# The low part of x: from GpSimd after the router's scores to VectorE ahead of its sum, with two buffers exchanged

**Profiler page.** One profiled execution on the slowest core, in us unless ns is written; L12 is line 12 of the kernel. 1 busy time (PEld: TensorE's weight loads), 2 busy tenths in 40 slices (PEclk: granted clock), 3 DMA queues, 4 the chain that ended last, 5 costly groups with the idle time before them and its releaser, 6 DMA issues.

```text
span 1318.9 us, 15305 instructions
## 1 busy us (share of the span) xinstructions
PE 1218.6 (92%) x5942; PEld 616.1 (47%) x5942; DVE 415.6 (32%) x1090; ACT 265.6 (20%) x478; POOL 10.0 (1%) x13
## 2 busy tenths in 40 slices
PE   7999999998997895998999998999998996977998
PEld 6864454444443442444544554444453452433443
DVE  4755233232222121224411234333222222321242
ACT  1512121211111120112312412121121221111121
POOL 0001000000000000000000001000000000000000
PEclk9999999999999897998999999999998998998999
DMA  9945599999999999999342334999999999999950
GB/s 370 422 180 239 208 427 424 421 423 424 429 423 425 425 426 427 424 421 420 153 192 96 125 127 179 413 421 422 424 426 427 424 424 425 426 426 424 425 228 32
DMA packets 46441, 461.57 MB, mean 350 GB/s; under 512 B 5281, under 2 KB 5538, under 8 KB 7202
## 3 DMA queue, kind: packets, MB, share of 16 engines
q1 hardware_dynamic: 45072, 454.98, 82.6%
q10 hardware_dynamic: 1298, 5.62, 1.1%
HBM read 459.53 MB, written 1.05 MB: 349 GB/s over the span
## 4 chain that ended last, share of the span: by engine, by line
PE 83%; DMA 9%; issue 3%; DVE 2%; DVEq 1%; ACT 1%; SPq 0%; ACTq 0%
PE ps L401 80%; DMA weights<-in_experts 8%; PE ps L478 1%; PE ps L617 1%; PE ps L623 1%; DMA lnp<-in_rows 1%; DVEq L1332 1%; DMA weights<-in_win 1%; DVE scratch L1177 0%; ACT scratch L812 0%; DVE gtmp L1172 0%; PE ps L751 0%; DVE scratch L1169 0%; ACT y_hi L812 0%; DVE y_lo L1295 0%
## 5 line engine op out<-in xcount | busy, mean ns | idle before, releaser
L401 PE MATMUL ps<-weights,scratch 128*64 128x512 f32 (+2 forms) x3232 | 676.0, 609 | 68.6 <-issue 35.3
L401 PEld LDWEIGHTS ps<-weights,scratch 128*64 128x64 f32 (+2 forms) x3232 | 216.5, 135 | 473.8 <-issue 462.9
L812 ACT ACTIVATE scratch<-ps 128x512 f32<-128x512 f32 (+2 forms) x196 | 101.1, 518 | 553.1 <-PE ps L401 547.5
L401 PE MATMUL ps<-weights,xT 128*128 128x512 f32 x320 | 140.3, 593 | 0.0
L1295 DVE SCALAR_TENSOR_TENSOR y_lo<-ps,slot_weight,y_hi 128x512 fp32r<-128x512 f32 x112 | 84.1, 751 | 158.0 <-ACT y_hi L812 158.0
L812 ACT ACTIVATE y_hi<-ps,slot_weight 128x512 fp32r<-128x512 f32 x112 | 77.0, 687 | 247.7 <-PE ps L401 247.7
L1285 DVE TENSOR_TENSOR scratch<-scratch,ps 128x256 f32<-128x256 f32 x56 | 23.6, 421 | 312.6 <-ACT scratch L812 312.6
L401 PE MATMUL ps<-onehot,x_hi 128*128 128x256 f32 x480 | 100.0, 290 | 0.0
L401 PE MATMUL ps<-onehot,x_lo 128*128 128x256 f32 x480 | 96.4, 282 | 0.0
L401 PEld LDWEIGHTS ps<-weights,xT 128*128 128x128 f32 x320 | 60.1, 191 | 70.9 <-issue 70.9
L401 PEld LDWEIGHTS ps<-onehot,x_hi 128*128 128x128 f32 x480 | 75.8, 189 | 26.1 <-issue 23.7
(11 more groups left out here) (162 smaller groups left out, 601.3 us busy)
## 6 DMA issues: line engine op xcount, KB each, us to landing
weights<-in_experts SPq DMA_DIRECT2D x128, 2048.0 KB, 23.0
weights<-in_experts SPq DMA_DIRECT2D x128, 1024.0 KB, 24.0
weights<-in_pgate SPq DMA_DIRECT2D x8, 1024.0 KB, 23.8
weights<-in_wkv SPq DMA_DIRECT2D x8, 1024.0 KB, 24.3
weights<-in_win SPq DMA_DIRECT2D x7, 1024.0 KB, 20.5
weights<-in_shared SPq DMA_DIRECT2D x6, 1024.0 KB, 17.4
weights<-in_wout SPq DMA_DIRECT2D x4, 1024.0 KB, 27.8
lnp<-in_rows ACTq DMA_DIRECT2D x4, 1024.0 KB, 5.7
```

The lines of the kernel that those rows point to most:

```text
L401: return nc.tensor.matmul(out, lhsT, rhs, start=first, stop=last, skip_group_check=shared_bank)
L812: return nc.scalar.activation(out, in_, f, **kw)
```

**Timings so far.**

| what | value |
| --- | --- |
| time, median of 3 runs | 1326.23 us (1325.14 to 1329.3) |
| the profiled execution | 1320.67 us, its span 1318.9 us |
| mean granted TensorE clock | 0.973 of full speed |
| TensorE matmul busy | 1218.6 us (92%) |
| VectorE busy | 415.6 us (32%) |
| ScalarE busy | 265.6 us (20%) |
| GpSimd busy | 10.0 us (1%), 13 instructions |
| DMA from 165 to 300 us | 423 GB/s, TensorE busy 135.0 of 135 us |
| DMA from 450 to 600 us | 424 GB/s, TensorE busy 133.6 of 150 us |

**Computes.**

```python
def reference(x, p, ln_g, ln_b, ...):
    for i in range(DEPTH):                       # DEPTH = 2
        mix = rglru_block(...) if i < N_A_LAYERS else moba_attention(...)
        x = layer_norm(DN_ALPHA * x + mix, ln_g[i, 0], ln_b[i, 0])
        ffn = moe_ffn(x, router_w[i], router_b[i], exp_w_gate[i], ...)
        x = layer_norm(DN_ALPHA * x + ffn, ln_g[i, 1], ln_b[i, 1])
        x = x + (p[i] @ ple_w[i]) * jax.nn.sigmoid(x @ ple_gate_w[i])

def moe_ffn(x, router_w, router_b, w_gate, w_up, w_down, s_gate, s_up, s_down):
    scores = jax.nn.sigmoid(xt @ router_w)
    choice = scores + router_b
    grp_score = lax.top_k(choice.reshape(N, 8, 8), 2)[0].sum(-1)
    # the best 4 of 8 groups, and in them the best 8 experts of a token
    ...
    def step(acc, blk):
        xs = xt[tok]
        hdn = jax.nn.silu(xs @ w_gate[e]) * (xs @ w_up[e])
        return acc.at[tok].add((hdn @ w_down[e]) * wt[:, None]), None
    ...
    shared = (jax.nn.silu(xt @ s_gate) * (xt @ s_up)) @ s_down
```

**Change tried.** The copy of a token tile to x_hi is made by ScalarE right after that tile's transposes are copied, ahead of the router's two sigmoids. The subtraction for x_lo is issued by VectorE before it waits for the scores; GpSimd's two instructions per layer go. x_hi now lies in z and x_lo in lnp. In layer 0 the first copy also waits for the mixer's last product, which reads z; x_lo waits until the whole first normalization has read lnp.

```diff
--- before.py
+++ after.py
@@ -145,8 +145,8 @@
             n = int(np.prod(shape[1:]))
             at[0] += n
             return split(name, shape, scratch_at + (at[0] - n) * 4)
-        x_hi = split("x_hi", [P, TC, D], lnp_at)
-        x_lo = split("x_lo", [P, TC, D], z_at)
+        x_hi = split("x_hi", [P, TC, D], z_at)
+        x_lo = split("x_lo", [P, TC, D], lnp_at)
         xg = cut(KC * 2 * P).rearrange("p (k s) -> p k s", k=KC)
         oh = cut_split("onehot", [P, TC, 2 * P])
         ohw = cut(TC * P).rearrange("p (c s) -> p c s", c=TC)
@@ -867,16 +867,21 @@
                       ).then_inc(S("xT_out"), 1)
 
             def moe(L):
+                def rounded(c):
+                    act.wait_ge(S("x1_out"), 4 * L + 2 * c + 2)
+                    if c == 0 and L == 0:
+                        act.wait_ge(S("mix_mm"), 2 * TC)
+                    a(x_hi[:, c, :], x_res[:, c, :], ACT.Copy).then_inc(S("x_hi"), 1)
+
                 deviation(3 * L, 0)
                 copy_xT(3 * L, 0, 4)
+                rounded(0)
                 deviation(3 * L, 1)
                 copy_xT(3 * L, 1, 6)
+                rounded(1)
                 for c in range(TC):
                     act.wait_ge(S("logit_mm"), 2 * L + c + 1)
                     a(score[:, c, :], PS[:, 4 + 2 * c, 0:NE], ACT.Sigmoid).then_inc(S("scored"), 1)
-                act.wait_ge(S("x1_out"), 4 * L + 2 * TC)
-                for c in range(TC):
-                    a(x_hi[:, c, :], x_res[:, c, :], ACT.Copy).then_inc(S("x_hi"), 1)
                 for c in range(TC):
                     act.wait_ge(S("shared_gu_mm"), 2 * L + c + 1)
                     a((sg, hh)[c], PS[:, 5 + 2 * c, 0:DE], ACT.Silu).then_inc(S("shared_silu"), 1)
@@ -1046,15 +1051,6 @@
             pool.wait_ge(S("pads0"), 4)
             nc.gpsimd.memset(ovs[:, 2:4], 0.0).then_inc(zero_ok, 1)
 
-            def moe(L):
-                for c in range(TC):
-                    pool.wait_ge(S("x_hi"), 2 * L + c + 1)
-                    nc.gpsimd.tensor_tensor(x_lo[:, c, :], x_res[:, c, :], x_hi[:, c, :].bitcast(F32), ALU.subtract
-                                            ).then_inc(S("x_lo"), 1)
-
-            moe(0)
-            moe(1)
-
 
         @block.vector
         def _(dve):
@@ -1161,6 +1157,13 @@
                         dve.wait_ge(S("mix_mm"), 4 * L + 2 * c + h + 1)
                         residual(c, h, mix_bank(L, c, h), (mixed, z)[L])
                     norm(3 * L, 2 * L, c, "x1_out", (mixed, z)[L])
+
+                for c in range(TC):
+                    dve.wait_ge(S("x_hi"), 2 * L + c + 1)
+                    if c == 0:
+                        dve.wait_ge(S("x1_out"), 4 * L + 2 * TC)
+                    v.tensor_tensor(x_lo[:, c, :], x_res[:, c, :], x_hi[:, c, :].bitcast(F32), ALU.subtract
+                                    ).then_inc(S("x_lo"), 1)
 
                 dve.wait_ge(S("scored"), 2 * L + TC)
                 step(v.tensor_tensor(choice, score, rb[:, L, :].unsqueeze(1).broadcast_to([P, TC, NE]), ALU.add))
```

**After the run.** Run time stayed within half a per cent, down by 0.49%.

The changed kernel takes 1319.1 us (median of 18 runs, 1317.44 to 1322.95) against 1326.12 us before (18 runs, 1319.14 to 1329.3). The ratio is 0.9951 with a 95% interval of 0.9938 to 0.9964, so the change takes off 6.5 us (4.8 to 8.2); the two medians as they stand differ by 7.0. The old times spread over 10 us, the new ones over 5.5.

The account below looks back on a forecast made before the run. The prediction took TensorE to be bounded by VectorE's routing chain where the change acts. Two layers of 2.3 us each take off 4.6 us (0.35%) from 1326.12 us, giving 1321.6 us, range 1319.0 to 1325.5.

Parts of the forecast that it names:

- GpSimd holds VectorE up, and without it two steps fall from 1.84 and 2.31 us to about 0.2: In VectorE's routing chain, two tiny steps beside GpSimd's subtractions fall to about 0.2 us; the chain ends 3.7 us earlier.
- What is added fits into idle time: Ahead of the router's scores, copies (1.99 us), table load (1.28 us) and VectorE's subtraction (about 1.2 us) end in time.
- TensorE gains 1.04 and 1.29 us, 2.3 us in a layer: In routing, TensorE's waits for selb (1.04 us) and for the shared hidden tile (1.29 us) go: 2.3 us a layer.
- The gain stays behind the stage: Behind routing, the experts' saturated DMA weight stream starts as much earlier, so the 2.3 us in a layer stays.
- The clock stood only among the risks: Slower, chance 0.04: new table loads or a worse TensorE clock outside DMA-bound stages cost more than the gain, some 1330 us.

**Why the prediction was right, and where it was short.**

The main cause of the measured 6.5 us is GpSimd's two subtractions per layer: beside them VectorE's routing steps with two inputs stand still, and TensorE waits for the end of that chain. With the subtractions given back to GpSimd, but run before the scores, the kernel gained the same (ratio 0.9949); started with the scores they left a gain of only 0.15% (ratio 0.9985, which its interval doesn't tell from 1); doubled they cost 0.7%. The time falls in two ways, through the waits themselves and through TensorE's clock behind them.

- **GpSimd holds VectorE up, and without it two steps fall from 1.84 and 2.31 us to about 0.2.** Right: 0.19 and 0.22 us. The Trainium skill, page "SBUF — State Buffer", section "Who interferes with whom", says that a VectorE instruction with two SBUF inputs contends with a GpSimd instruction that reads SBUF, and that whoever is second waits for the whole instruction. The traces agree: steps with two inputs took 2.31 to 2.38 us beside subtractions of about 2.35 us, and the maxima with one input kept their 1.19 us.
- **What is added fits into idle time.** Right: the copies, the table load and VectorE's subtraction (1.23 us, forecast 1.2) end before the scores are needed, with 0.32 and 0.85 us to spare, and the stretch of TensorE's work ahead of the stage lasts 18.18 us with and without them.
- **TensorE gains 1.04 and 1.29 us, 2.3 us in a layer.** The right mechanism, mis-sized: the stage between the gate and up product and the end of the shared expert fell from 16.11 to 13.43 us in both layers, 2.68 each, 5.4 in all instead of 4.6. The sum of the two waits leaves out that TensorE, when it doesn't stop, starts the next work before the end of the last one shows. The ranking product starts 0.19 us before the end of gate and up, where it used to start 1.01 us after it, which is 1.20 us instead of 1.04; the transposes of the hidden tile start 0.26 us after the ranking instead of 1.72, which is 1.46 instead of 1.29.
- **The gain stays behind the stage.** Right for the first 180 us, not shown for the whole. From the shared expert's end, the first stretch of the experts takes 179.65 us (within 0.02) in every trace, so the stream of weights is shifted. Further on, single traces differ by 1 to 3 us, also for the same kernel (503.1 and 505.3 us for the part behind layer 1's routing in two traces of before), so the span of one trace against another hides a gain of this size: 1318.9 against 1317.9. Of the 2.1 us between those two traces of before, 1.6 come from another fall of the clock, behind a wait of 2 us near the end of layer 1's experts.
- **The clock stood only among the risks.** This is the term that was missing. In a second trace of the kernel before, TensorE's granted clock fell from 1.00 to 0.50 at the end of the second wait, and the shared expert's down product took 6.46 us instead of 3.70; the two stages lost 3.02 and 1.70 us by it. In the changed kernel TensorE has no such gap, and both stages stayed at 1.00, in its trace and in that of the kernel with GpSimd's subtractions run early. With one product whose result nothing uses put into each wait of the kernel before and nothing else changed, the kernel took 0.25% less, 3.3 us (ratio 0.9975, 0.9955 to 0.9994). The Trainium skill, page "TensorE: Matmul & The Clock Gate", Part 1, describes the clock as gated by how busy TensorE has been, with 1.2 GHz as the idle state; the traces agree in direction: 0.50 in this stage came only behind the gaps, 1.00 stood where they were gone or filled, but behind the same gaps the clock also stayed at 1.00 in one trace.

The forecast of 1321.6 us was therefore 2.5 us above the measured 1319.1, and its 4.6 us lie just under the interval of 4.8 to 8.2. The parts found add up to 5.4 + 3.3 = 8.7 us, more than the measured 6.5, but the 3.3 us carry an interval of 0.8 to 6.0, so the two agree. Whether some of the gain is lost again in the last 500 us stays open. Both traces without the waits have the second fall of the clock near the end (505.7 and 505.9 us), of the six others three have it (504.8 to 505.3) and three don't (502.9 to 503.2), so it comes without the change too, and two traces can't tell whether the change makes it more frequent. The fastest executions hint at a loss: 1317.44 us for the changed kernel against 1319.14 for the one before, 1.7 us and not 5.4.

**What to carry to other kernels.**

An engine with 1% of busy time can set the pace of another: look for small instructions of one form that take ten times their usual time, and at what GpSimd does at that moment. Here it was enough to move that work into a stretch where VectorE waits anyway. And price a short TensorE gap by more than its length: where it may be followed by half clock, its cost varies from run to run, so compare medians of many runs, and stages rather than spans of single traces.

**What the runs showed of the hardware.**

- A gap of 1.04 us and one of 1.29 us, with 0.4 us of small products between them, were followed by a clock of 0.50 in one trace of a kernel and by 1.00 in another of the same kernel. The cost was 3.02 us in one layer and 1.70 in the other. Gaps of 0.20 and 1.29 us were followed by 0.50 in one layer and by 1.00 in the other, in one trace; a gap of 2.0 to 2.2 us by 0.50 in five of eight traces.
- VectorE's step is held to the end of the GpSimd instruction in progress: 1.00 or 1.84 us for the first, by when GpSimd had begun, and 2.3 to 2.4 us for each further one.
- The same 128x1024 subtraction took 2.35 us on GpSimd and 1.23 us on VectorE.
- Useless work in a wait made the kernel faster, 1321.84 us against 1325.82 on the same chip.
